# Meta keys from raw weights in four 32-column tiles, and value mixes in plain fp32, in a hybrid attention and expert block

## The diff under test

The meta keys are multiplied from the raw fp32 chunk in four column tiles of 32, 128 features each, so that a meta item's norm, rotation and turn work on 128 columns with all partitions. The norms of the 512 tokens come from squares of the transposed tokens, added up by VectorE and summed over partitions by four small products; the token rows are loaded later, for the mixes alone. The mixes multiply whole fp32 rows and probabilities: one product where there were three, and no low halves of either. The weights lie in DRAM so that a partition's part of a chunk is contiguous; the first chunk and the tokens come in five pieces instead of eight; several buffers and loads are moved, and the engines' lists are arranged anew.

```diff
+PIECES = ((0, 1), (1, 2), (2, 4), (4, 6), (6, 8))
-        x_hi = over("x_hi", "ring", R2, [NT, D], F32R)
-        x_lo = [over(f"x_lo{i}", "V", i * D, [D], F32R) for i in range(NT)]
+        xsq = over("xsq", "ring", R3, [KD, SEQ])
-        chunk_lo = [over(f"chunk_lo{i}", "chunks", i * KD * W, [KD, W], F32R) for i in range(2)]
+        chunk_lo = [over(f"chunk_lo{i}", *place, [KD, W], F32R) for i, place in enumerate((("V", 0), ("chunks", KD * W)))]
-        PT_hi = over("PT_hi", "ring", R3, [NT, BLOCKS, MIX_HEADS * BQ], F32R)
-        PT_lo = over("PT_lo", "kT", 0, [NT, BLOCKS, MIX_HEADS * BQ], F32R)
+        PT = over("PT", "ring", R3, [NT, BLOCKS, MIX_HEADS * BQ])
...
@@ loads
-            def load(dst, signals, w, c0, k_tiles=KD):
-                v = w.rearrange("(k p) n -> p k n", p=P)
+            def load(dst, signals, w, g, k_tiles=KD):
                 n = k_tiles // 2
                 for h in range(2):
-                    sp.dma_start(dst[:, h * n:(h + 1) * n, :], v[:, h * n:(h + 1) * n, c0:c0 + dst.shape[-1]]).then_inc(signals[h], 16)
+                    sp.dma_start(dst[:, h * n:(h + 1) * n, :], w[g, :, h * n:(h + 1) * n, :]).then_inc(signals[h], 16)
-            for i in range(NT):
-                sp.dma_start(xin[i], x[i * P:(i + 1) * P, :]).then_inc(x_in[i], 16)
...
             load(w_q[1], landed["Q"], w_in, FQ)
+            sp.wait_ge(s["kv_item"], NT + 1)
+            load(w_gate[0][0], landed["GA"], w_in, GATES)
             sp.wait_ge(s["kv_item"], ITEMS)
-            load(w_gate[0][0], landed["GA"], w_in, GATES)
+            load(w_gate[0][1], landed["GA"], w_in, GATES + 1)
+            for i in range(NT):
+                sp.dma_start(xin[i], x[i * P:(i + 1) * P, :]).then_inc(x_in[i], 16)
...
@@ TensorE
+                if i == META_ITEM:
+                    pe.wait_ge(s["own_ready"], 1)
+                    for k in range(KD):
+                        if g and k % 4 == 0:
+                            pe.wait_ge(landed["FK"][k // 4], 16)
+                        for c in range(4):
+                            q = slice(c * THIRD, c * THIRD + PADDED)
+                            ins = mm(bank(n % 4)[q, 0:P], hTo[:, k, OWN:], chunk[g][:, k, c * P:(c + 1) * P], start=(k == 0), stop=(k == KD - 1))
+                        if g and k == KD // 2 - 1:
+                            ins.then_inc(s["meta_half"], 1)
+                    ins.then_inc(s["kv_item"], 1)
+                    return
...
+            def norms(_):
+                pe.wait_ge(squares_added, KD - 1)
+                for t in range(NT):
+                    ins = mm(PS[:, 5 * W + t:5 * W + t + 1], xsq[:, 0, t * P:(t + 1) * P], ones[:, 0:1], start=True, stop=True)
+                ins.then_inc(norm_mm, 1)
...
@@ keys_mix
-                    for n, (rows, mixed) in enumerate(((x_hi[:, i, fs], PT_hi), (x_hi[:, i, fs], PT_lo), (x_lo[i][:, fs], PT_hi))):
-                        begin = (i, n) == (0, 0)
-                        if i < 2:
-                            mm(early[:, i * cols:], rows, blocks(mixed[:, i, i:2, :]), start=begin, stop=False)
-                        mm(late[:, (b0 - 2) * cols:], rows, blocks(mixed[:, i, b0:, :]), start=begin, stop=False)
+                    if i < 2:
+                        mm(early[:, i * cols:], xin[i][:, fs], blocks(PT[:, i, i:2, :]), start=(i == 0), stop=False)
+                    mm(late[:, (b0 - 2) * cols:], xin[i][:, fs], blocks(PT[:, i, b0:, :]), start=(i == 0), stop=False)
@@ VectorE
+            def square(j):
+                dve.wait_ge(s["sq_ready"], j + 1)
+                for k in range(*PIECES[j]):
+                    if k:
+                        if k > 1:
+                            dve.wait_ge(squares_added, k - 1)
+                        tt(xsq[:, 0, :], xsq[:, 0, :], xsq[:, k, :], ALU.add).then_inc(squares_added, 1)
...
             def split(a):
                 ks = slice(2 * k, 2 * k + 2)
-                dve.wait_ge(s["w_high"], KD + k + 1)
+                dve.wait_ge(s["w_high"], len(PIECES) + k + 1)
+                if k < 2:
+                    dve.wait_ge(s["meta_half"], 1)
+                else:
+                    dve.wait_ge(s["kv_item"], HEAD_OF[(1, META_ITEM)] + 1)
                 tt(chunk_lo[1][:, ks, :], chunk[1][:, ks, :], w_hi[1][:, ks, :].bitcast(F32), ALU.subtract).then_inc(s["w_split"], 1)
-            def PT_(t):
-                dve.wait_ge(s["PT_high"], t + 1)
-                if t == 0:
-                    dve.wait_ge(s["scores_ready"], 8)
-                tt(PT_lo[:, :, :, PT_cols(t)], PT_src(t), PT_hi[:, :, :, PT_cols(t)].bitcast(F32), ALU.subtract).then_inc(s["PT_low"], 1)
```

More of the change, by code:

```diff
@@ L39 @@
 N_FOX = 8
-DQ, DK, DVO, FQ, FK, FV = (i * W for i in range(6))
+DQ, DK, DVO, FQ, FK, FV, GATES = range(7)
 BLOCKS = NT
@@ L46 @@
 FF = 6 * W
-GATES = FF + N_FOX
+PIECES = ((0, 1), (1, 2), (2, 4), (4, 6), (6, 8))
+PIECE_OF = [j for j, (a, b) in enumerate(PIECES) for _ in range(a, b)]
 PH, NKEYS, TOPK = 8, 128, 16
@@ L74, with build @@
 A_HALF = N_META + 2 * P
-def build(nc, x, x_t, meta, x_own, own_t, x_res, w_in, b_gate, w_bd, w_bf, w_out, w_pq, subkeys_t, uv,
+def build(nc, x, x_t, meta, x_own, own_t, x_res, w_in, w_ff, b_gate, w_bd, w_bf, w_out, w_pq, subkeys_t, uv,
           ident_c, dup_c, small_c, gains, lam_rows, rope_c, rope_s, masks, dec_sel, gain_ffn, out):
@@ L148, in build @@
         tg = bias
[L150 to L158, removed]
+        yT = over("yT", "V", 0, [2, 4, OWN])
+        yd = over("yd", "V", W, [2, P])
+        merged = over("merged", "V", W + 2 * P, [W])
+        mT = over("mT", "V", 2 * W + 2 * P, [4, 2, OWN])
+        pqs = [over(f"pqs{i}", "V", 3 * W + 2 * P + i * W, [W]) for i in range(2)]
+        dup = over("dup", "V", 5 * W + 2 * P, [2, P])
+        y_junk = over("y_junk", "V", 5 * W + 4 * P, [P])
+        dot_junk = over("dot_junk", "V", 5 * W + 4 * P, [D])
+        stack = over("stack", "kT", KD * W, [OWN])
         gffn = over("gffn", "V", 4 * D, [W])
@@ L243, in build @@
         x_in = [sem(f"x_in{i}") for i in range(ITEMS + 1)]
-        xT_in = [sem(f"xT_in{i}") for i in range(KD)]
-        first_in = [sem(f"first_in{i}") for i in range(KD)]
+        norm_mm, squares_added = sem("norm_mm"), sem("squares_added")
+        xT_in = [sem(f"xT_in{j}") for j in range(len(PIECES))]
+        first_in = [sem(f"first_in{j}") for j in range(6)]
         own_in = sem("own_in")
@@ L276, in build @@
             "ACT": [
[L277 to L284, removed]
@@ new lines, in build @@
+                 ("split", (0, 0)), ("square", 0), ("xsplit", 0), ("square", 1), ("xsplit", 1), ("split", (0, 1)), ("xsplit", 2), ("square", 2),
+                 ("split", (0, 2)), ("square", 3), ("split", (0, 3)), ("xsplit", 3), ("xsplit", 4), ("square", 4), ("split", (0, 4)), ("own", 0),
+                 ("norm", 0), ("post", 0), ("post", 1), ("headT", 0), ("norm", 1), ("post", 2), ("split", (1, 0)), ("split", (1, 1)),
+                 ("split", (1, 2)), ("zcopy", 0), ("split", (1, 3)), ("post", 3), ("norm", 2), ("post", 4), ("headT", 1), ("headT", 2), ("post", 5),
@@ new lines, in build @@
+                 ("out", 0), ("keys_mix", 0), ("keys_mix", 1), ("keys_mix", 2), ("keys_mix", 3), ("keys_mix", 4), ("keys_mix", 5), ("keys_mix", 6),
+                 ("keys_mix", 7), ("value_diff", 0), ("gate_read", 1), ("ydT", 0), ("yf", 0), ("merge", 0), ("h2", 0), ("pq", 0), ("pqT", 0),
+                 ("pq", 1), ("soft", 0), ("h2dup", 0), ("pqT", 1), ("soft", 1), ("pq", 2), ("pq", 3), ("pqT", 2), ("pqT", 3)],
+            "DVE": [
+                 ("xsplit", 0), ("split", (0, 0)), ("square", 1), ("xsplit", 1), ("split", (0, 1)), ("xsplit", 2), ("split", (0, 2)),
+                 ("split", (0, 3)), ("xsplit", 3), ("square", 2), ("xsplit", 4), ("split", (0, 4)), ("square", 3), ("tables", 0), ("square", 4),
+                 ("own", 0), ("norm", 0), ("post", 0), ("post", 1), ("norm", 1), ("post", 2), ("split", (1, 0)), ("split", (1, 1)), ("split", (1, 2)),
+                 ("split", (1, 3)), ("post", 3), ("post", 4), ("post", 5), ("lam", 0), ("forget", 0), ("post", 6), ("norm", 2), ("decay", 0),
+                 ("post", 7), ("post", 8), ("post", 9), ("headT", 8), ("post", 10), ("score", 0), ("score", 1), ("score", 2), ("mix", 1), ("score", 3),
+                 ("gate_read", 0), ("mix", 3), ("score", 4), ("score", 5), ("mix", 4), ("score", 6), ("mix", 5), ("score", 7), ("mix", 6), ("mix", 7),
+                 ("PTm", 0), ("gate_read", 1), ("keys_mix", 0), ("keys_mix", 1), ("keys_mix", 2), ("keys_mix", 3), ("keys_mix", 4), ("keys_mix", 5),
+                 ("keys_mix", 6), ("keys_mix", 7), ("value_diff", 0), ("merge", 0), ("out", 0), ("h2", 0), ("top", 0), ("choose", (0, 0)),
+                 ("choose", (0, 1)), ("soft", 0), ("top", 1), ("choose", (1, 0)), ("choose", (1, 1)), ("soft", 1)]}
@@ L466, in headT @@
                 b0 = (4 + n % 2) * W
-                for j in range(4):
```

(77 more changed lines are left out.)

230 lines of the change are left out of this document (105 added, 125 removed).

## What the kernel has to compute

```python
h = rmsnorm(concat([meta_tokens(16), x(512)]), g)        # 528 x 1024, fp32
proj = h @ w_in                                          # dq dk dv fq fk fv f_logit ga gb
dq, dk = rope(rmsnorm(dq)), rope(rmsnorm(dk))            # 2 maps x 4 heads x 64
o  = softmax(mask_chunk(dq @ dk.T / 8)) @ dv             # 4 heads, dv 128
y_a = rmsnorm(o[0] - lam * o[1]) * 0.8
fq, fk = rmsnorm(fq), rmsnorm(fk)                        # 8 heads x 64
y_b = softmax(causal(fq @ fk.T / 8 + c_t - c_s)) @ fv    # c = cumsum(log_sigmoid(f_logit))
x = x + (sigmoid(ga) * (y_a @ w_bd) + sigmoid(gb) * (y_b @ w_bf)) @ w_out
# PEER: 8 heads, top 16 of 128 x 128 product keys; 128 experts for each token
q = rmsnorm(x) @ w_q;  s1, s2 = top16(q1 @ k1.T), top16(q2 @ k2.T);  best = top16(s1 + s2)
x = x + sum_e softmax(best)_e * gelu(h2 . u_e) * v_e
```

## Baseline

| | |
|---|---|
| time, median of 3 | 400.74 us (400.66 to 416.79) |
| profiled execution: its time, its span | 398.0 us, 396.2 us (core 0, slowest) |
| TensorE, VectorE, ScalarE busy | 289.2, 236.9, 107.7 us |
| TensorE busy in 0 to 20, 20 to 40, 40 to 60, 60 to 80 us | 15.09, 16.15, 18.84, 20.00 us |
| TensorE busy in 80 to 100, 100 to 120, 120 to 140 us | 19.71, 18.12, 18.55 us |
| VectorE busy in 0 to 20, 20 to 40, 40 to 60, 100 to 120 us | 6.80, 10.09, 17.65, 17.88 us |
| DMA share and rate, 240 to 300 us | 0.99, 337 GB/s |
| gathers (software queue) | 67.11 MB of 114.34 MB |

### One profiled run, no edit

One profiled execution on the slowest core, in us unless ns is written; L12 is line 12 of the kernel. 1 busy time (PEld: TensorE's weight loads), 2 busy tenths in 40 slices (PEclk: granted clock), 3 DMA queues, 4 the chain that ended last, 5 costly groups with the idle time before them and its releaser, 6 DMA issues.

```text
span 396.2 us, 3981 instructions; the slowest of 8 cores (388.4 to 396.2 us)
## 1 busy us (share of the span) xinstructions
PE 289.2 (73%) x1356; PEld 144.7 (37%) x1356; DVE 236.9 (60%) x600; ACT 107.7 (27%) x242; POOL 79.7 (20%) x85
## 2 busy tenths in 40 slices
PE   5978899999997998898735546463656666666565
PEld 5757765773657997334410001010100011000000
DVE  2445896978793221216488988878655554555443
ACT  3662557845662241101221031103000000000000
POOL 2000100000000000003632338732543243332000
PEclk9889899999998999999985869965855555555556
DMA  7999991578999907995799999999999999999992
GB/s 169 306 294 282 331 309 47 170 255 244 300 326 341 320 8 237 315 318 205 258 304 336 342 346 337 347 343 339 344 309 342 338 344 342 344 329 343 334 343 99
DMA packets 32922, 114.34 MB, mean 289 GB/s; under 512 B 3621, under 2 KB 4645, under 8 KB 24709
## 3 DMA queue, kind: packets, MB, share of 16 engines
q0 software_dynamic: 9360, 67.11, 49.8%
q1 hardware_dynamic: 23541, 46.96, 37.7%
HBM read 113.80 MB, written 0.26 MB: 288 GB/s over the span
## 4 chain that ended last, share of the span: by engine, by line
DMA 32%; PE 30%; DVE 22%; ACT 6%; issue 5%; SPq 2%; POOL 1%; DVEq 0%
DMA ring<-uv,idx 30%; PE PS L477 10%; PE PS L589 4%; PE PS L726 4%; DVE dot_junk L1313 3%; DMA chunk<-w_in 2%; PE PS L588 2%; SPq L367 2%; PE PS L529 2%; POOL ring L1376 1%; DVE chunk_lo L1016 1%; DVE ss L1054 1%; PE PS L618 1%; PE PS L606 1%; PE PS L434 1%
## 5 line engine op out<-in xcount | busy, mean ns | idle before, releaser
L726 PE MATMUL PS<-ring,diag 128*64 128x512 f32 x256 | 109.9, 967 | 80.8 <-DVE diag L1302 80.8
L1376 POOL DMA_INDIRECT ring<-uv,idx x63 | 72.6, 1153 | 236.0 <-DVE idx L1239 140.8
L1313 DVE CUSTOM_DVE_ANT_0 dot_junk<-ring,h2dup 128x1024 f32<-128x1024 f32 x64 | 78.2, 1222 | 43.3 <-DMA ring<-uv,idx 43.2
L726 PEld LDWEIGHTS PS<-ring,diag 128*64 128x64 f32 x256 | 17.8, 190 | 171.8 <-DVE diag L1302 160.9
L947 ACT ACTIVATE act<-dots 128x1 f32<-128x1 f32 x64 | 13.0, 203 | 159.9 <-DVE dots L1313 159.9
L1302 DVE TENSOR_SCALAR diag<-stack,act,gate 128x64 f32<-128x64 f32 x64 | 26.7, 417 | 16.4 <-ACT act L947 16.3
L434 PE MATMUL PS<-w_hi,h_hi 128*128 128x512 f32 x64 | 26.6, 415 | 6.4 <-DVE chunk_lo L1012 6.4
L435 PE MATMUL PS<-w_hi,h_lo 128*128 128x512 f32 x64 | 26.3, 411 | 0.0
L436 PE MATMUL PS<-chunk_lo,h_hi 128*128 128x512 f32 x64 | 26.3, 411 | 0.0
L477 PE MATMUL PS<-chunk,hTo 128*64 128x512 f32 x96 | 22.4, 601 | 0.3 <-DVE heads L1063 0.3
L1171 DVE TENSOR_SCALAR mix_fox<-PS,small 128x256 f32<-128x256 f32 x8 | 3.9, 485 | 21.7 <-PE PS L591 21.7
(11 more groups left out here) (244 smaller groups left out, 427.3 us busy)
## 6 DMA issues: line engine op xcount, KB each, us to landing
chunk<-w_in SPq DMA_DIRECT2D x14, 1024.0 KB, 13.0
pq_chunk<-w_pq SPq DMA_DIRECT2D x8, 1024.0 KB, 15.8
w_value<-w_in SPq DMA_DIRECT2D x4, 1024.0 KB, 18.0
out_chunk<-w_out SPq DMA_DIRECT2D x4, 1024.0 KB, 17.8
xT<-x_t SPq DMA_DIRECT2D x8, 256.0 KB, 7.5
chunk<-w_in SPq DMA_DIRECT2D x8, 256.0 KB, 7.8
xin<-x SPq DMA_DIRECT2D x4, 512.0 KB, 10.9
w_branch<-w_bd SPq DMA_DIRECT2D x2, 1024.0 KB, 17.8
```

The lines of the kernel that those rows point to most:

```text
L726: ins = mm(PS[h * OWN:(h + 1) * OWN, 5 * W:6 * W], diag[:, j % 4, :], ring[j % RING][:, D + h * W:D + (h + 1) * W], start=(j == 0), stop=( ...
L1313: nc.vector.tensor_tensor_reduce(out=dot_junk, in0=ring[j % RING][:, 0:D], in1=h2dup, scale=1.0, scalar=0.0, op0=ALU.mult, op1=ALU.add, ac ...
L1376: nc.gpsimd.indirect_dma_start(ring[j % RING], None, uv, bass.IndirectOffsetOnAxis(ap=idx[:, j:j + 1], axis=0)).then_inc(gathered[j % RING ...
```

## Expected

Expert gathers filling the DMA engines bound the kernel from about 200 us; before that, TensorE and VectorE alternating. The terms 2 + 5 + 4 - 5 = 6 us sooner gave 394.5 us, range 388 to 400 us.

## Measured

Faster: a run takes 1.4% less time than it did.

The kernel after takes 393.69 us (median; 393.25 to 395.81) where the kernel before took 400.7 us: a ratio of 0.986, 95% interval 0.983 to 0.989. In many later executions, among them 13 of the 14 of the kernel before, one half of the chip or both were granted about 0.81 of the clock in the front and the time was 407 to 418 us; such times are compared only with one another.

A forecast was written before the change was run, and what follows sets the result against it.

The forecast's parts named there:

- 2 us at the start: Kernel start: TensorE's 6.4 us wait for first low halves of weights shrinks by 2 us through whole-row loads in fewer issues.
- 5 us in the key products: Key stage: less vector work before the second chunk's split, smaller meta norms and rotations, shorter meta products; together 5 us sooner.
- 4 us ahead of the mixes: Before the mixes: TensorE's 2.4 us low-half wait goes, VectorE loses four row splits and six low halves; 4 us gained.
- 5 us back in the mixes: Mixes: a plain fp32 step costs 3.8 us against 3.14 us, 5 us more in all for eight steps.
- The end moves one for one with the first expert index: Expert gathers, from about 200 us: bytes unchanged, so the end shifts exactly with when the first expert indices are known.
- The case against: Front: split and norms wait for products, four tiles run serially; 5 us lost, mixes 5 us, 409 us; over 2% slower: 0.06.

## Afterwards

### Why the prediction was right, and which of its terms were not

The prediction said 394.5 us, 388 to 400 us, six microseconds sooner, from four terms: 2 us at the start, 5 us in the key products, 4 us ahead of the mixes, 5 us back in the mixes. Measured were 393.7 us against 400.7 us, ratio 0.986. Two terms were far off, one gain and one loss were not foreseen, and they cancel: that the total came so close is in part luck. The terms below are read from one execution of each kernel, and these two are only 4.0 us apart (398.0 and 394.0 us); where the other 3 us of the medians arise, the traces do not show.

**The main cause of the gain is the key stage: the second key round no longer stands behind VectorE's split.** That round is the products of the 512 tokens with the second key chunk; the split is VectorE's subtraction that makes the low halves of that chunk. The round starts 7.8 us earlier in the mean of eight cores (55.3 to 47.4 us). VectorE starts the split 1.9 us earlier, since the rotation tables and the scaling of the own tokens left its path, and the round follows 1.4 us after the split's start where it was 7.4 us. A product of 1.0 us that turns the norms now comes behind that point, so 6.8 us are won. TensorE after and before, on the slowest cores (start us, us, what, idle before):

```profile
45.88 1.95 PE L456 MATMUL PS<-chunk,hTo 128*32 128x128 f32 x64
47.76 0.66 PE L481 MATMUL PS<-ident,heads 128*128 128x128 f32 x4
48.47 0.47 PE L431 MATMUL PS<-w_hi,h_hi 128*128 128x512 f32 x1
```

```profile
51.38 0.47 PE L431 MATMUL PS<-w_hi,hm 128*128 128x512 f32 x1 [0.37 <-DVE chunk_lo L1016]
...
56.25 1.04 PE L512 MATMUL PS<-ident,r_cols 128*8 128x128 f32 x8
57.22 0.50 PE L434 MATMUL PS<-w_hi,h_hi 128*128 128x512 f32 x1
```

The predicted term was 5 us, but its reasons were partly wrong. It counted the shorter meta products and the smaller norms of the meta items. The meta items' norms come behind the split in both kernels. With half of both meta products left out of the kernel before, the second key round started no earlier (57.0 against 56.7 us at the same clock). TensorE waited 3.0 us for the split instead, and on one core another 1.4 us for a small copy by ScalarE, which the turning product needs. In the old lists that copy comes behind a reduction of VectorE that follows the split. So two moves count, and not the length alone: the raw chunk lets the second meta product run ahead of the split, and the turning product with its copy no longer stands in front of the round. In this new order the length does count, as the split must not overwrite the raw chunk before half of that product is done; on four of the eight cores VectorE idles 0.2 to 0.9 us for it, on the slowest:

```profile
47.09 4.63 DVE L1047 TENSOR_TENSOR chunk_lo<-chunk,w_hi 128x1024 fp32r<-128x1024 f32 x4 [0.21 <-PE PS L456]
```

VectorE's part is confirmed by a run: with the tables and the scaling put back late in the kernel after, the key round started 2.3 us later and the time rose from 390.9 to 392.7 us. The two moves were not undone, so their 6 us are read from the traces alone and not divided between them.

**The start, 2 us, was wrong.** The first key product came 0.8 us sooner on the slowest core, but the fourth key item ended at 37.9 us against 38.0 us; the norms' product of 1.1 us and waits of 5.2 us for vector work took it back, and a granted clock of 0.81 from 26 us on seems to have a part in it: in a later trace of the same kernel without such a stretch that item ended 1.0 us sooner in the mean. With the weights laid out row by row as before, in 31,577 packets and not 19,161, the second key round and the first gather came no later than on the same chip with contiguous weights (46.1 against 46.8 us, 172.8 against 173.2 us). The Trainium skill, page "DMA: Bandwidth & Descriptors", section "Why small descriptors are slow (HBM only)", says of putting consecutive descriptors together in packets that it is "only worth it at ≤256 B desc size". The pieces here were of 2 KB, and that longer ones brought nothing is in line with it.

**Ahead of the mixes, 4 us, was mis-sized.** The way from the second key round to the first mix was 64.2 us before and 64.7 us after, 1.0 us of it the product that moved in: 0.5 us gained. A granted clock of 0.81 for some 15 us hid part of the gain: in a later trace of the kernel after, at the full clock, the way was 63.2 us, which makes 2.0 us. With plain fp32 mixes alone in the kernel before, at a clock of 0.81, the way was 0.7 us shorter. The low halves that went away had been hidden behind TensorE, which was busy 39.7 of 40 us from 60 to 100 us; only the last wait of 2.4 us stood on the path.

**The mixes, 5 us back, cost 3.1 us** (26.5 to 29.6 us for eight steps). The price of a column was right to a tenth (3.58 us for a step, 3.8 us predicted); eight times the difference to the 3.12 to 3.14 us of a step before is 3.5 to 3.7 us. But the first step before took 4.75 us on seven of the eight cores. It followed the wait of 2.4 us, and the granted clock fell to half in it:

```profile
122.50:125.50 3.00, 3.00 (x13) 3.00 (x12) 0.00 (x0) 0.00 (x0) 0.00 (x0) 0.50 1.03 378
```

On the eighth core the clock stayed, and the first step took 3.2 us. In the kernel after the wait is 0.7 us, the clock does not fall there on any core, and the first step takes 3.7 us; this gave back 1.4 us. Stretches at 0.81 on four cores cost 0.7 us in the mean: without them the eight steps take 28.8 us. At a clock of 0.81 throughout, plain mixes alone made the kernel before 3.1 us slower. The Trainium skill, page "FP8 and Floating Point Precision", section "TensorE Precision Notes", says that true FP32 makes four passes through the array; that a step then costs little more than three reduced products is what the rows show.

**The value products gained 1.9 us that were not foreseen.** From their start to the branches it took 9.8 us before and 7.9 us after. Before, TensorE idles 1.95 us in the middle of them for nothing that the profile shows:

```profile
157.77 0.62 PE L618 MATMUL PS<-mix_fox,w_value 128*64 128x64 f32 x14 [1.95 <-issue]
```

In the kernel after that gap is absent. It is also absent in the kernel before with half the meta products or with plain mixes, at the lower clock, so it is not shown to be the change that removed it. Why it was there stays open.

**"The end moves one for one with the first expert index" failed.** The front's terms sum to 6.8 + 0.5 - 3.1 + 1.9, the 6.2 us by which the branches start earlier, and the first gather did go out 6.4 us earlier; the last one only 3.1 us earlier. (In the later trace without stretches at 0.81 the first gather was 9.7 us ahead and the last one 5.8 us.) In ScalarE's new list the second gate softmax, which waits for VectorE's second top-k, comes ahead of the copy of the third query part. TensorE idles 9.9 us for that copy, and the ninth gather, which waits for the last query product, goes out at 204.7 instead of 198.7 us. The windows of the kernel after, core 1 (busy us of TensorE, its weight loads, VectorE, ScalarE, GpSimd; granted clock, DMA share, GB/s):

```profile
190.00:195.00 5.00, 0.00 (x0) 0.00 (x0) 3.54 (x19) 0.00 (x0) 0.00 (x0) 0.91 0.99 300
...
205.00:210.00 5.00, 2.60 (x28) 1.35 (x24) 0.23 (x2) 2.62 (x5) 2.75 (x3) 1.00 0.44 162
```

From 205 to 210 us the DMA engines are busy 0.44 of the time: 2.8 us of the gather stream are lost. With the old lists put back there the stream took 173.0 us instead of 176.0 us, and the kernel 387.3 and 387.6 us; on the same chip the kernel with the new lists, and weights row by row, took 390.0 us. So the change as a whole holds back about 3 us of what its front wins.

**The case against did not come.** It had the four tiles run one after another and the split wait for the raw product, with 5 us lost in the front. The tiles ran side by side, 1.88 us against the 1.8 us predicted, and the split waited 0.9 us at most. (By its own terms that case gives 400.7 + 5 + 5 = 410.7 us, not 409 us.)

### What to carry to other kernels

Before pricing shorter work on one engine, ask which engine's event ends the wait just behind it: meta products cut in half bought nothing while VectorE's split, and a copy behind it, ended the waits, and 2.5 us of vector work put back into that path cost 1.8 us. A stage that is bound by transfers ends early only if it is also fed without a gap: follow the issue of every early transfer, not just of the first. Compare the granted clock of two traces stretch by stretch before a difference is put down to the code: the first gather of the same kernel went out 3.3 us later where two stretches had 0.81. And one item put too early in an in-order list, here a softmax that waits for another engine, can hold up copies that had nothing to do with it.

### What the runs showed of the hardware

- Four products of 32 rows and 128 fp32 columns side by side run as one: eight steps of four in 1.88 us, 0.235 us for each step.
- Plain fp32 costs 3.58 us for 1,920 columns and the two meta products, three fp32r products 3.14 us: 14% more, at full clock. At a granted clock of 0.81 the eight steps took 36.2 against 29.8 us, 21% more. From the full clock to 0.81 a plain step went from 3.58 to 4.33 us (21%), a step of reduced products from 3.12 to 3.56 us (14%).
- Right after TensorE had waited 2.4 us at the mixes, its granted clock was 0.50 for about 3.4 us on seven cores of the kernel before, and the step there took 4.75 instead of 3.12 us. After a wait of 0.7 us in the kernel after it did not fall.
- The same kernel was granted 1.00 between 20 and 175 us on all cores in one trace and 0.81 for two to four stretches in another; the first gather went out at 172.8 and 176.1 us.
- Gathers of 1 MB kept 337 to 341 GB/s between 240 and 300 us in both kernels; 2 KB or longer pieces of the weights made no difference to anything that was measured.
